# First norm of a two-layer backbone: four fold buffers, all scaling of x on VectorE, and six instead of four row blocks folded in two modulation slots

### What does this kernel compute?

```python
def rmsnorm(x, g):
    xf = x.astype(jnp.float32)
    y = xf * lax.rsqrt(jnp.mean(xf * xf, axis=-1, keepdims=True) + RMS_EPS)
    return (y * g.astype(jnp.float32)).astype(x.dtype)

def modulate(x, g, shift, scale):
    return rmsnorm(x, g) * (1 + scale[:, None, :]) + shift[:, None, :]

def adaln_params(cond, w, b):
    return jnp.split(jax.nn.silu(cond) @ w + b, N_MOD, axis=-1)
...
    for l in range(DEPTH):
        sh_p, sc_p, g_p, sh2_p, sc2_p, g2_p = adaln_params(cond_ctx, w_mod[l], b_mod[l])
        sh_s, sc_s, g_s, sh2_s, sc2_s, g2_s = adaln_params(c, w_mod[l], b_mod[l])
        hp = modulate(xp, norm_mix[l], sh_p, sc_p)
        hs = modulate(xs, norm_mix[l], sh_s, sc_s)
        if l % 2 == 0:
            ...
            q, k, v, z, xbc, dt = even_inputs(hp, w_in_even[e])
```

### What does the change do?

The four slots of the first norm get a fold buffer each, so that ScalarE begins slots 2 and 3 without waiting for TensorE. The rows of reciprocal roots (`RB`) move from `MI` to the tile of the squares, to make room for them. VectorE multiplies all eight blocks of x by `RB`, behind all folds, and GpSimd has nothing left in this stage. In slots 2 and 3 six row blocks are folded by VectorE instead of four, and TensorE multiplies two instead of four. ScalarE takes blocks 0, 2, 4 and 6 of the final scale and shift instead of 0, 1, 5 and 6.

```diff
-        folds = MI[:, 0:2048].rearrange("p (s c n) -> p s c n", s=2, c=2)
+        folds = MI[:, :].rearrange("p (s c n) -> p s c n", s=4, c=2)
+
+        def fold_place(n):
+
+            return n if n < 4 else n % 2
 
         def mod_begin(act, n, w):
 
-            if n >= 2:
+            if n >= 4:
                 act.wait_ge(mod_used.sem, n - 1)
             for c in range(2):
-                act.activation(folds[:, n % 2, c, :], w[:, 0:512], ACT.Copy, scale=condT[:, 0, c:c + 1])\
+                act.activation(folds[:, fold_place(n), c, :], w[:, 0:512], ACT.Copy, scale=condT[:, 0, c:c + 1])\
                    .then_inc(mod_begun.sem, 1)
...
         def first_norm(upto):
 
-            RB = MI[:, 2048:2048 + T]
+            RB = F1[:, 0:T]
             SQ = F1[:, :].rearrange("p (k t) -> p k t", k=KD)
-            folded = 4
-            pool_blocks, act_blocks = (5, 6, 7), (0, 1, 5, 6)
-
-            def scale(eng, k):
-                return eng.tensor_tensor(xk[:, k, :], xk[:, k, :], RB, ALU.mult)
+            folded = (4, 4, 6, 6)
+            act_blocks = (0, 2, 4, 6)
...
-                @block.gpsimd
-                def _(pool):
-                    pool.wait_ge(rms_ready.sem, rms_ready.at(NC))
-                    for n, k in enumerate(pool_blocks):
-                        pool.wait_ge(x_in[min(k // 3, 2)].sem, 16)
-                        scale(nc.gpsimd, k).then_inc(scaled_by_pool.sem, 1)
...
                     for k in act_blocks:
-                        if k in pool_blocks:
-                            act.wait_ge(scaled_by_pool.sem, scaled_by_pool.at(pool_blocks.index(k) + 1))
-                        else:
-                            act.wait_ge(scaled_ready.sem, scaled_ready.at(k + 1))
+                        act.wait_ge(scaled_ready.sem, scaled_ready.at(k + 1))
...
                     for n in range(4):
-                        mod_products(pe, n, mod_first[n], folded)
+                        mod_products(pe, n, mod_first[n], folded[n])
...
                     fold(3)
                     dve.wait_ge(rms_ready.sem, rms_ready.at(NC))
                     for k in range(KD):
-                        if k not in pool_blocks:
-                            dve.wait_ge(x_in[min(k // 3, 2)].sem, 16)
-                            scale(nc.vector, k).then_inc(scaled_ready.sem, 1)
+                        dve.wait_ge(x_in[min(k // 3, 2)].sem, 16)
+                        nc.vector.tensor_tensor(xk[:, k, :], xk[:, k, :], RB, ALU.mult).then_inc(scaled_ready.sem, 1)
```

More of the change, by code:

```diff
@@ L288, in hybrid_step @@
         mix_low, mix_low_pool = count("mix_low"), count("mix_low_pool")
-        scaled_by_pool = count("scaled_by_pool")
         dve_own = Chain(count("dve_own").sem)
@@ L352, in mod_fold @@
                 for c in range(2):
-                    f, g = folds[:, n % 2, c, :], condT[:, k, c:c + 1]
+                    f, g = folds[:, fold_place(n), c, :], condT[:, k, c:c + 1]
                     last = k == blocks - 1 and c == 1
@@ L371, in mod_products @@
                 for c in range(2):
-                    mm = nc.tensor.matmul(PS[:, 7, at + c:at + c + 1], folds[:, n % 2, c, cols], ones[:, 0:1],
+                    mm = nc.tensor.matmul(PS[:, 7, at + c:at + c + 1], folds[:, fold_place(n), c, cols], ones[:, 0:1],
                                           start=True, stop=True)
@@ L556, in fold @@
                         dve.wait_ge(mod_loaded[n].sem, 16)
-                        mod_fold(dve, n, mod_first[n], folded)
+                        mod_fold(dve, n, mod_first[n], folded[n])
                     fold(0)
@@ L581, in _ @@
                         if k not in act_blocks:
[L582 to L585, removed]
+                            dve.wait_ge(scaled_ready.sem, scaled_ready.at(k + 1))
                             for cond, out, x in spans(k):
@@ L592, in first_norm @@
             rms_ready.close(NC)
-            scaled_ready.close(KD - len(pool_blocks))
-            scaled_by_pool.close(len(pool_blocks))
+            scaled_ready.close(KD)
         def tile_products(pe, i, m, n, terms, banks=8):
```

### Where does the old version spend its time?

The page is one execution under the profiler, slowest core; times in us unless marked ns, Lnnn a source line. Parts: engine busy times, 40 slices in busy tenths (PEclk is TensorE's granted clock), DMA queues, the critical chain, the costliest instruction groups (busy, mean ns, idle before and its releaser), DMA issues. The chain is left out here.

```text
span 3555.0 us, 46469 instructions
## 1 busy us (share of the span) xinstructions
PE 3324.5 (94%) x18040; PEld 2879.2 (81%) x18040; DVE 2001.8 (56%) x3367; ACT 911.5 (26%) x1743; POOL 593.4 (17%) x550
## 2 busy tenths in 40 slices
PE   7999998978959999999999979999988999999997
PEld 5665554544539999999999968888888999999996
DVE  4995541247974755544555577565456554455446
ACT  2213441122133431121112153322243122111221
POOL 1010000017641310111101002322232011111110
PEclk6999999999979999999999999999999999999998
DMA  5661001000024311111111022222142111111111
GB/s 234 235 266 44 24 22 51 24 0 24 1 116 114 115 42 42 36 47 41 43 42 39 24 93 62 60 66 64 51 131 83 42 36 47 41 41 35 47 47 54
DMA packets 161694, 233.52 MB, mean 66 GB/s; under 512 B 17260, under 2 KB 135700, under 8 KB 156812
## 3 DMA queue, kind: packets, MB, share of 16 engines
q1 hardware_dynamic: 161548, 231.53, 19.4%
HBM read 214.86 MB, written 16.63 MB: 65 GB/s over the span
## 5 line engine op out<-in xcount | busy, mean ns | idle before, releaser
L1639 PE MATMUL PS<-AHL,WH 128*128 128x384 f32 x3072 | 782.8, 335 | 6.0 <-DVE WL L1907 6.0
L1639 PE MATMUL PS<-Y,WH 128*128 128x384 f32 x3072 | 780.1, 334 | 3.1 <-issue 3.1
L1927 DVE SCALAR_TENSOR_TENSOR XT<-PS,MOD,XT 128x384 f32<-128x384 f32 (+2 forms) x1024 | 495.0, 514 | 225.2 <-PE PS L1639 225.1
L1639 PEld LDWEIGHTS PS<-AHL,WH 128*128 128x128 f32 x3072 | 557.5, 189 | 6.6 <-DVE WL L1907 6.6
L1639 PEld LDWEIGHTS PS<-Y,WH 128*128 128x128 f32 x3072 | 554.5, 188 | 4.2 <-issue 3.7
L1639 PE MATMUL PS<-AHL,WL 128*128 128x384 f32 x1536 | 514.9, 335 | 0.0
L1639 PE MATMUL PS<-Y,WL 128*128 128x384 f32 x1536 | 513.0, 334 | 0.0
L1914 DVE TENSOR_TENSOR AHL<-SQ,AHL 128x384 fp32r<-128x384 f32 x192 | 157.4, 820 | 433.0 <-ACT AHL L1740 433.0
L1841 POOL TENSOR_TENSOR SQ<-RT 128x384 f32<-128x384 f32 x192 | 180.2, 938 | 1319.2 <-ACT RT L1735 1299.8
L602 PE MATMUL PS<-HT,WR 128*128 128x384 f32 x960 | 323.2, 497 | 18.2 <-DMA WR<-in_wslots 10.9
L1729 ACT ACTIVATE WH<-WU 128x1024 fp32r<-128x1024 f32 x128 | 135.5, 1059 | 726.8 <-DMA WU<-in_wff 726.8
(11 more groups left out here) (331 smaller groups left out, 4443.4 us busy)
## 6 DMA issues: line engine op xcount, KB each, us to landing
WU<-in_wff SPq DMA_DIRECT2D x128, 512.0 KB, 3.5
XT<-in_wmod SPq DMA_DIRECT2D x13, 2048.0 KB, 10.1
F<-in_wmod SPq DMA_DIRECT2D x9, 2048.0 KB, 9.1
OWR<-in_wslots SPq DMA_DIRECT2D x24, 768.0 KB, 5.0
WR<-in_wslots SPq DMA_DIRECT2D x8, 2048.0 KB, 8.2
PW<-in_wslots SPq DMA_DIRECT2D x24, 512.0 KB, 4.6
OWOR<-in_wslots SPq DMA_DIRECT2D x24, 512.0 KB, 4.2
EX<-b_rows SPq DMA_DIRECT2D x72, 128.0 KB, 3.2
```

What stands on the lines that cost most here:

```text
L1639: mm = nc.tensor.matmul(out, wt(w), x, start=(n == 0 and i == 0), stop=(n == len(terms) - 1 and i == 2))
L1927: ins = nc.vector.scalar_tensor_tensor(out=x, in0=PS[:, 3 + j % 4, a - c * TC:e - c * TC], scalar=MOD[:, l, 40 + b, cond:cond + 1], in1=x, ...
```

### What were the times without the change?

| | before |
|---|---|
| median of three runs | 3557.57 us (3556.3 to 3557.73) |
| the profiled execution | 3556.85 us, span 3555.0 us |
| PE (TensorE matmul) busy | 3324.5 us, 94% |
| DVE (VectorE) busy | 2001.8 us, 56% |
| ACT (ScalarE) busy | 911.5 us, 26% |
| POOL (GpSimd) busy | 593.4 us, 17% |

### Faster or slower?

The kernel needs nearly the same time, 0.17% less.

The changed kernel took 3546.87 us (median of 22 runs, 3540.08 to 3554.71), the kernel before beside it 3553.0 us (median of 22 runs, 3546.81 to 3560.12). The ratio is 0.9983 with a 95% interval of 0.9976 to 0.9990: 6.1 us faster, and with the interval between 3.6 and 8.5 us.

The account below looks back on a forecast made before the run. The prediction took the first norm as bound by a chain through VectorE, stretched by GpSimd, then TensorE. Modulation values starting at 67.7 instead of 74.32 gave 3557.6 - 6.6 = 3551.0 us, range 3547.6 to 3553.9.

Parts of the forecast that it names:

- GpSimd stretched the folds by 5.8 us: Slots 2 and 3, first norm: GpSimd's scaling holds up VectorE's twelve folds, 14.17 - 2 x 4.19 = 5.8 us excess.
- the twenty folds would end at 57.4 us: First norm: VectorE starts at 43.51 as before and folds twenty operations at 0.69 us each, until 57.4.
- the eight scales at 67.6: First norm, behind the folds: VectorE scales eight blocks of x at 1.27 us each, until 67.6.
- the operations on the modulation values start at 67.7: First norm, behind VectorE's scales: modulation values start at 67.7 instead of 74.32, 6.6 us earlier.
- TensorE be off the path: Slots 2 and 3: TensorE has 64 products left, starts slot 3 at 57.4 and is done by 64.3.
- The forecast gain of 6.6 us: First norm: modulation values start 6.6 us earlier, with the work behind them the same in amount.
- two more fold buffers give nothing: First norm: extra fold buffers by themselves give nothing, as VectorE's folds are issued back to back.
- the gain moves on to the end unchanged: Behind the first norm: later waits are all on semaphores, so the 6.6 us gain should shift to the end unchanged.
- the level that the sum was taken from: Whole kernel: starting time of 3557.6 us, from which 6.6 us was subtracted to give 3551.0 us.
- one or two us from the clock in the next stage: Next stage: TensorE starts at half clock for at least 4.4 us; a sooner or later rise moves the sum that much.
- The prediction's rival: Ahead of projection: TensorE's 10 us idle keeps half clock some 30 us, costing 13 us, giving 3564 us; slower overall 0.03.

### Why the direction and the size were right, and the absolute time was not

**The main cause.** The first norm needs four slots of modulation weights. VectorE adds up ("folds") some row blocks of each slot and TensorE multiplies the rest; then x, scaled by its reciprocal roots, gets its shift and scale, and the projection follows. From the first fold of slot 2 to the start of the projection it took:

| version | us |
|---|---|
| kernel before | 38.14 |
| six blocks folded in slots 2 and 3, alone | 33.95 |
| the same with four buffers | 33.95 |
| VectorE scales all of x, alone | 32.25 |
| VectorE scales all of x, six blocks folded, two buffers | 30.98 |
| the changed kernel | 30.98 |

The changed kernel is 7.16 us shorter here, and this is what made the whole 6.1 us faster (3553.0 to 3546.87 us, medians of 22 runs each; ratio 0.9983, interval 0.9976 to 0.9990, which is 3.6 to 8.5 us and holds the 7.16). With VectorE scaling all of x as the only change the kernel took 3546.91 us against 3552.45, ratio 0.9985 (0.9975 to 0.9994). The larger part is that GpSimd's three multiplications no longer run beside VectorE's folds: taking them away alone brought 5.89 us, folding deeper alone 4.19 us, and folding deeper once GpSimd is silent the last 1.27 us (32.25 to 30.98). The two don't add up to 10.08 because two chains end the stage. With GpSimd silent and four blocks folded, TensorE's 96 products of slots 2 and 3 end last, and VectorE waits 6.18 us for them. With the products cut to 64 as well, TensorE is done before VectorE's eight scales, and VectorE's own 13.59 us of folds and 10.23 us of scales set the end.

**Step by step.** The prediction said that GpSimd stretched the folds by 5.8 us, read from twelve folds in 14.17 us against six in 4.19 us elsewhere. Right: with the scaling on VectorE alone six folds took 4.19 us each time, and with GpSimd put back into the changed kernel its twenty folds went from 13.59 to 19.47 us. The Trainium skill says in "SBUF — State Buffer", section "Who interferes with whom", that a VectorE instruction with two inputs in SBUF contends with a GpSimd instruction that reads SBUF, and that the ports the two share are an exclusive lock. The folds and GpSimd's multiplications are such a pair, and the trace agrees: three folds took 1.92, 3.10 and 3.09 us instead of 0.75, each ending 0.55 us behind the GpSimd operation beside it. By that rule the eight scales of 1.27 us each on VectorE have no such delay left in this stage, and they had none: 10.23 us for eight.

That the twenty folds would end at 57.4 us, the eight scales at 67.6, the operations on the modulation values start at 67.7 and TensorE be off the path was right: 57.24 (43.65 + 13.59), 67.39 (57.16 + 10.23) and 67.31 us, with no wait for TensorE. The forecast gain of 6.6 us until the projection came out as 7.02 (81.65 to 74.63), 7.16 counted from the first fold. The difference is in small terms: twenty folds took 13.59 us instead of 13.8, and the first operation on the values overlapped the last scale.

That two more fold buffers give nothing was right: the changed kernel with only two of them took the same 30.98 us.

That the gain moves on to the end unchanged fits the medians (6.1 us, interval 3.6 to 8.5), and can't be seen in a single pair of executions: the two profiled spans, 3555.0 and 3552.9 us, differ by 2.1 us only. The part behind the projection, the same instructions in both, took 3473.35 us in one (3555.0 - 81.65) and 3478.3 us in the other (3552.9 - 74.63). The granted clock accounts for most of it. By the trace's clock records TensorE was at its lower level, 1.2 GHz, for 196.6 us of this part in the kernel before and for 208.4 us in the changed one. At half speed the some 12 us more cost at most 6 us, an estimate that takes TensorE as busy and as the bound throughout; 4.9 us were measured. One such place, in windows over nearly the same work (stretch, length, busy us of PE, PEld, DVE, ACT and POOL with counts, granted clock, DMA share, GB/s), in the kernel before and in the changed one:

```profile
809.00:847.00 38.00, 30.10 (x117) 16.53 (x116) 30.16 (x17) 8.61 (x15) 31.90 (x10) 0.94 0.17 56
```

```profile
803.00:843.00 40.00, 32.02 (x118) 17.17 (x116) 30.86 (x17) 8.96 (x15) 32.41 (x11) 0.90 0.17 53
```

and the same two ScalarE operations in both timelines, the first within these windows and the second behind them:

```profile
823.68 0.60 ACT L1332 ACTIVATE WR<-PS 128x512 f32<-128x512 f32 x1 [7.02 <-PE PS L1295]
...
850.76 0.60 ACT L1332 ACTIVATE WR<-PS 128x512 f32<-128x512 f32 x1 [14.44 <-PE PS L1295]
```

```profile
818.18 0.60 ACT L1317 ACTIVATE WR<-PS 128x512 f32<-128x512 f32 x1 [7.02 <-PE PS L1280]
...
846.85 0.60 ACT L1317 ACTIVATE WR<-PS 128x512 f32<-128x512 f32 x1 [16.03 <-PE PS L1280]
```

The mean granted clock was 0.90 of 40 us against 0.94 of 38 us, which is 8.0 against 4.6 us at half clock (twice the missing share): 3.4 us more, which by an estimate costs half of that, up to 1.7 us. The lead of the changed kernel is 5.50 us at the first operation and 3.91 us at the second, where ScalarE's wait for TensorE is 16.03 us instead of 14.44. So the lead shrank by 1.6 us (5.50 - 3.91), about what the clock costs here.

**The step that failed** is the level that the sum was taken from, and with it the range. 3557.57 us was the median of three runs that lay within 1.4 us, and was treated as the kernel's time; 22 runs of the same kernel gave 3553.0 us and ran from 3546.8 to 3560.1, six of them at 3556.3 or above. That the first three were all among these six may be chance; no run shows another reason. Taken from 3553.0, the same gain of 6.6 us gives 3546.4 us, and 3546.87 was measured. The range of 3547.6 to 3553.9 allowed for one or two us from the clock in the next stage, and put the clock's changes over the rest of the span at nothing. What the clock is worth over the whole span is seen in the 22 runs of the changed kernel:

| mean granted clock | runs | mean time, us |
|---|---|---|
| 0.964 | 1 | 3553.3 |
| 0.965 | 6 | 3551.5 |
| 0.966 | 4 | 3548.7 |
| 0.967 | 6 | 3544.7 |
| 0.968 | 3 | 3544.1 |
| 0.969 | 2 | 3540.6 |

Some 2.7 us for each thousandth of mean clock, and the profiled execution of the changed kernel, at 0.965, is the slowest of the 22. That the two go together is shown; what makes the clock dip here in one execution and not in the next was not tried. The prediction's rival, a longer idle time of TensorE ahead of the projection (10.27 us instead of 7.37) that holds its clock down for some 30 us, did not come about. The windows from the projection's start, in the changed kernel, in the one with two fold buffers put back, and in the kernel before (same columns):

```profile
74.60:80.60 6.00, 5.97 (x10) 3.27 (x11) 0.00 (x0) 0.00 (x0) 1.58 (x7) 0.50 0.85 317
80.60:85.00 4.40, 4.40 (x15) 2.63 (x14) 1.02 (x2) 1.71 (x3) 0.00 (x0) 1.00 1.04 443
```

```profile
74.65:78.00 3.35, 3.32 (x5) 1.85 (x6) 0.00 (x0) 0.00 (x0) 1.59 (x7) 0.50 0.72 225
78.00:82.00 4.00, 4.00 (x14) 2.39 (x13) 0.00 (x0) 0.00 (x0) 0.00 (x0) 1.00 1.05 442
```

```profile
81.60:86.20 4.60, 4.55 (x7) 2.52 (x8) 0.00 (x0) 0.00 (x0) 1.62 (x7) 0.50 0.81 281
```

The clock stayed at half for 6.0 us in the first and 3.4 us in the second, with the same 10.27 us of idle time ahead. With 7.37 us of idle time it was 4.6 us in the kernel before, and 3.3, 5.0 and 3.3 us with VectorE scaling all of x as the only change, with GpSimd's part put back into the changed kernel, and with deeper folds alone. So the length of the idle time doesn't explain the difference. The Trainium skill says in "TensorE: Matmul & The Clock Gate", section "What's actually happening", that the number of matmuls run at the lower clock varies from run to run of one kernel; the values of 6.0 and 3.4 us, of kernels that are alike from there on, agree.

### What carries over to other kernels?

Work handed to GpSimd isn't free because GpSimd is idle: three multiplications with operands in SBUF, 8.67 us on GpSimd, held VectorE up for 5.9 us on the critical path and took 3 x 1.27 = 3.8 us of work off VectorE, which then sat idle 10.29 us for TensorE anyway. Read the durations of single operations where two engines overlap, as a group's mean hides three long ones (1.92, 3.10 and 3.09 us among twelve that took 14.17 in all). And forecast a small gain as a ratio or a difference: the level of one kernel, taken from three runs, can be off by more than the gain.

### What did the runs show that was not expected?

VectorE and GpSimd took turns in the kernel before, one fold to one GpSimd operation, although VectorE had more folds ready: the second and third GpSimd operation started (44.84 and 47.87 us) while a fold was still going on, and held up the fold behind it in turn. So the loss was 5.88 us with twenty folds (19.47 with GpSimd, 13.59 without) and 5.9 with twelve. GpSimd's own operations were longer as well, 3.07 and 3.06 us for the two that followed a fold against 2.62 us for the first.

The half-clock time at the start of one and the same projection was between 3.3 and 6.0 us in the profiled executions of six kernels, and the some 3470 us of identical instructions from there on ranged from 3468.7 us (3545.8 - 77.13, deeper folds alone) to 3478.3 us (the changed kernel): 9.6 us between executions of the same instructions, more than the whole effect of the change. TensorE was at half clock for 191.9 us of this part in the first and for 208.4 us in the second.
